# Retention's float32 products replaced by high and low part products, with GpSimd forming the low parts of the decayed operands and of the state

## The edit

Each of the 56 products becomes three one-pass matmuls on float32r parts. ScalarE copies the three decayed operands of a tile, and the state, to high parts; GpSimd subtracts for their low parts; the values get high parts on ScalarE and low parts on VectorE where VectorE copied them before. The decayed operands have one buffer instead of two. Apart from that, the softmax shares of attention are multiplied by one broadcast instruction instead of four, and the saves of x are counted on two semaphores so that the buffers of the values' high parts can lie in the space of x.

```diff
@@ TensorE, piece B
-                    pe.wait_ge(ret_sd, n + 1 + CREDIT)
-                    pe.wait_ge(ret_kd, n + 1 + CREDIT)
-                    pe.wait_ge(ret_qd, n + 1 + CREDIT)
+                    pe.wait_ge(ret_low, (2 * RT - 1) * r + 2 * c + 1)
...
-                    nc.tensor.matmul(ret_o, s_dec[:, c % 2, :], v, start=True, stop=c == 0)
+                    v = (v_hi[slot][:, c, :], v_lo[:, slot, c, :])
+
+                    def split_product(dst, j, x, first, last):
+                        w_h, w_l = dec_hi[:, j, :], dec_lo[:, j, :]
+                        nc.tensor.matmul(dst, w_h, x[0], start=first, stop=False)
+                        nc.tensor.matmul(dst, w_h, x[1], start=False, stop=False)
+                        return nc.tensor.matmul(dst, w_l, x[0], start=False, stop=last)
+
+                    split_product(ret_o, 1, v, True, c == 0)
                     if c > 0:
-                        nc.tensor.matmul(ret_o, q_dec[:, c % 2, :], (state_s if c == RT - 1 else state_p)[:, :],
-                                         start=False, stop=True)
-                    nc.tensor.matmul(ret_dl, k_dec[:, c % 2, :], v, start=True, stop=True).then_inc(ret_B, 1)
+                        split_product(ret_o, 0, (state_hi[:, :], state_lo[:, :]), False, True)
+                    split_product(ret_dl, 2, v, True, True).then_inc(ret_B, 1)
@@ ScalarE
+            def v_high(e, h):
+                act.wait_ge(v_t, 2 * h + e + 1)
...
+                dst = v_hi[h % 2][:, :, e * P:(e + 1) * P]
+                nc.scalar.activation(dst[:, 0:RT - 1, :], att[:, 0:512].rearrange("p (r n) -> p r n", n=P), ACT.Copy)
+                nc.scalar.activation(dst[0:DEC, RT - 1, :], att[0:DEC, SEQ:SEQ + P], ACT.Copy).then_inc(v_hi_ready, 1)
...
             def state_piece(piece, c, r):
+                n = 5 * r + c
+                if piece == "A":
+                    act.wait_ge(ret_sd, n + 1 + CREDIT)
+                    act.wait_ge(ret_kd, n + 1 + CREDIT)
+                    nc.scalar.activation(dec_hi[:, :, :], dec[:, :, :], ACT.Copy).then_inc(ret_high, 1)
+                elif piece == "B" and c < RT - 1:
+                    act.wait_ge(ret_state, n + 1 + CREDIT)
...
+                    nc.scalar.activation(state_hi[:, :], (state_s if c == RT - 2 else state_p)[:, :], ACT.Copy
+                                         ).then_inc(ret_high, 1)
@@ VectorE
-                    for j in range(GROUP):
-                        ins = nc.vector.tensor_scalar(prob[0:nq, j, k0:k1], prob[0:nq, j, k0:k1], den[0:nq, j:j + 1], None,
-                                                      ALU.mult)
-                    ins.then_inc(att_prob, 1)
+                    width = k1 - k0
+                    shares = den[0:nq, :].rearrange("p (j o) -> p j o", o=1).to_broadcast([nq, GROUP, width])
+                    nc.vector.tensor_tensor(prob[0:nq, :, k0:k1], prob[0:nq, :, k0:k1], shares, ALU.mult
+                                            ).then_inc(att_prob, 1)
...
+                dve.wait_ge(v_hi_ready, 2 * h + e + 1)
...
+                nc.vector.tensor_tensor(dst[:, 0:RT - 1, :], att[:, 0:512].rearrange("p (r n) -> p r n", n=P),
+                                        high[:, 0:RT - 1, :], ALU.subtract)
@@ GpSimd
             def ret_piece(piece, c, r, slot):
                 n = 5 * r + c
-                if piece == "A" and c < RT - 1:
-                    stage_k(c + 1, r, slot)
+                if piece == "A":
+                    if c < RT - 1:
+                        stage_k(c + 1, r, slot)
+                    if c > 0:
+                        pool.wait_ge(ret_high, (2 * RT - 1) * r + 2 * c)
+                        nc.gpsimd.tensor_tensor(state_lo[:, :], (state_s if c == RT - 1 else state_p)[:, :],
+                                                state_hi[:, :].bitcast(F32), ALU.subtract).then_inc(ret_low, 1)
+                    pool.wait_ge(ret_high, (2 * RT - 1) * r + 2 * c + 1)
+                    nc.gpsimd.tensor_tensor(dec_lo[:, :, :], dec[:, :, :], dec_hi[:, :, :].bitcast(F32), ALU.subtract
+                                            ).then_inc(ret_low, 1)
```

More of the change, by code:

```diff
@@ L428, in encoder_layer @@
         ck_row = place("ck_row", [P, P])
+        state_hi = place("state_hi", [P, RV], F32R, at=cursor[0])
         k_row = place("k_row", [P, 2, P])
@@ L440, in encoder_layer @@
         kr = place("kr", [P, 2, PADROWS])
-        vr = place("vr", [P, 2, RT, RV])
+        v_lo = place("v_lo", [P, 2, RT, RV], F32R)
+        v_end = d_at + slab - RT * RV * 4
+        v_hi = [place("v_hi0", [P, RT, RV], F32R, at=v_end - RT * RV * 4), place("v_hi1", [P, RT, RV], F32R, at=v_end)]
         gr_at = cursor[0]
@@ L446, in encoder_layer @@
         rk_st = place("rk_st", [P, 2, P])
-        q_dec = place("q_dec", [P, 2, P])
-        s_dec = place("s_dec", [P, 2, P])
-        k_dec = place("k_dec", [P, 2, P])
+        dec_hi = place("dec_hi", [P, 3, P], F32R)
+        dec = place("dec", [P, 3, P], at=cursor[0])
+        dec_lo = place("dec_lo", [P, 3, P], F32R)
+        q_dec, s_dec, k_dec = (dec[:, n, :] for n in range(3))
         o_norm = place("o_norm", [P, 2, RV])
@@ L455, in encoder_layer @@
         grstd = place("grstd", [P, 1])
+        state_lo = place("state_lo", [P, RV], F32R)
         split_at = (nc.sbuf_usable_end - 3 * slab) // 32 * 32
@@ L565, in encoder_layer @@
         att_t0, att_t1, att_pv, att_out = sem("att_t0"), sem("att_t1"), sem("att_pv"), sem("att_out")
-        ret_kst, ret_qd, ret_A, ret_sd, ret_kd = (
-            sem("ret_kst"), sem("ret_qd"), sem("ret_A"), sem("ret_sd"), sem("ret_kd"))
+        ret_high, ret_low, v_hi_ready = sem("ret_high"), sem("ret_low"), sem("v_hi_ready")
+        x_saved_v = sem("x_saved_v")
+        ret_kst, ret_A, ret_sd, ret_kd = (
+            sem("ret_kst"), sem("ret_A"), sem("ret_sd"), sem("ret_kd"))
         ret_B, ret_state, ret_mom, ret_grstd, ret_norm, ret_C, ret_gated = (
@@ L582, in encoder_layer @@
         tf_sum, tf_hi, tf_lo, wd_added = sem("tf_sum"), sem("tf_hi"), sem("tf_lo"), sem("wd_added")
-        gate_ready, u3_ready, f_ready, f_hi, f_lo = (
-            sem("gate_ready"), sem("u3_ready"), sem("f_ready"), sem("f_hi"), sem("f_lo"))
+        gate_ready, f_ready, f_hi, f_lo = (
+            sem("gate_ready"), sem("f_ready"), sem("f_hi"), sem("f_lo"))
         res_parked, proj_parked, back_in, res_done = sem("res_parked"), sem("proj_parked"), sem("back_in"), sem("res_done")
@@ L589, in encoder_layer @@
         dve_top, dve_rot, dve_ret, dve_y = sem("dve_top"), sem("dve_rot"), sem("dve_ret"), sem("dve_y")
-        act_passed, dve_passed, pool_passed = sem("act_passed"), sem("dve_passed"), sem("pool_passed")
+        passed = sem("passed")
         CREDIT = 1
@@ L1282, in settled @@
             def settled():
-                act.sem_inc(act_passed, 1)
+                act.sem_inc(passed, 1)
             act.dma_start(ident, table_in[:, T_ID:T_ID + P]).then_inc(ident_in, 16)
@@ L1380, in head_job @@
                     nc.scalar.activation(tb[:, :], zt[:, a, :], ACT.Sigmoid).then_inc(sg_ready, 1)
-            def state_piece(piece, c, r):
+            def v_high(e, h):
+                act.wait_ge(v_t, 2 * h + e + 1)
+                if e == 0:
+                    act.wait_ge(x_saved_v, 16 * 3)
+                    if h > 0:
+                        act.wait_ge(x_saved, 16 * (KD - 3))
+                        act.wait_ge(ret_B, 5 * (h - 1) + CREDIT)
+                dst = v_hi[h % 2][:, :, e * P:(e + 1) * P]
+                nc.scalar.activation(dst[:, 0:RT - 1, :], att[:, 0:512].rearrange("p (r n) -> p r n", n=P), ACT.Copy)
+                nc.scalar.activation(dst[0:DEC, RT - 1, :], att[0:DEC, SEQ:SEQ + P], ACT.Copy).then_inc(v_hi_ready, 1)
+            def state_piece(piece, c, r):
+                n = 5 * r + c
[5 more added lines that the diff above has]
+                    act.wait_ge(ret_state, n + 1 + CREDIT)
+                    if c == 0 and r == 0:
+                        act.wait_ge(out_done, 16 * 6)
+                    if c == RT - 2:
+                        act.wait_ge(state_in_s, 16 * (r + 1))
+                    nc.scalar.activation(state_hi[:, :], (state_s if c == RT - 2 else state_p)[:, :], ACT.Copy
+                                         ).then_inc(ret_high, 1)
                 if piece == "A" and c == 1:
@@ L1388, in state_piece @@
                                   ).then_inc(state_in_s, 16)
-                elif piece == "B" and c >= RT - 2:
+                if piece == "B" and c >= RT - 2:
                     out, st, done = ((r_p, state_p, state_p_out), (r_s, state_s, state_s_out))[c - (RT - 2)]
@@ L1393, in state_piece, with pieces @@
                     act.dma_start(out[0, 0, span(r, 1)].rearrange("a d e -> d (a e)"), st[:, :]).then_inc(done, 16)
-            def pieces(place, b, r):
+            def pieces(place, b, r, h=None):
                 for kind, piece, c in PLACES[place]:
@@ L1400, in pieces @@
```

(41 more changed lines are left out.)

## What the kernel has to compute

```python
def retention_block(state, q, k, v, log_g):
    ...
    s = jnp.einsum('blhd,bmhd->bhlm', q, k) * decay
    intra = jnp.einsum('bhlm,bmhe->blhe', s, v)
    cross = jnp.einsum('blhd,bhde->blhe', q, state) * jnp.exp(log_g[None, :] * (n[:, None] + 1.0))[None, :, :, None]
    k_dec = jnp.exp(log_g[None, :] * (float(L) - 1.0 - n[:, None]))
    new_state = (jnp.exp(log_g * float(L))[None, :, None, None] * state
                 + jnp.einsum('blhd,blhe,lh->bhde', k, v, k_dec))
    return new_state, intra + cross
...
o_r = head_group_norm(o_r).reshape(B, L, RET_HEADS * RET_VALUE_DIM).astype(x.dtype) * jax.nn.silu(g_r)
```

## The kernel as it stood

| what | value |
|---|---|
| time, median of 3 runs | 968.54 us (968.25 to 969.1) |
| the profiled execution's own time | 968.38 us |
| its span in the trace | 966.6 us |
| TensorE busy | 959.1 us (99%), 7191 matmuls |
| VectorE busy | 625.5 us (65%) |
| ScalarE busy | 475.5 us (49%) |
| GpSimd busy | 156.1 us (16%) |
| chain that ended last | TensorE 98%, VectorE 1% |
| granted TensorE clock, 108 to 312 us | 1.00 |
| the same stretch, busy shares | VectorE 0.61 to 0.71, ScalarE 0.37 to 0.42, GpSimd 0.13 to 0.20 |

### Profiler output for the unedited kernel

One profiled execution on the slowest core, in us unless ns is written; L12 is line 12 of the kernel. 1 busy time (PEld: TensorE's weight loads), 2 busy tenths in 40 slices (PEclk: granted clock), 3 DMA queues, 4 the chain that ended last, 5 costly groups with the idle time before them and its releaser, 6 DMA issues.

```text
span 966.6 us, 19195 instructions
## 1 busy us (share of the span) xinstructions
PE 959.1 (99%) x7191; PEld 941.0 (97%) x7191; DVE 625.5 (65%) x1279; ACT 475.5 (49%) x919; POOL 156.1 (16%) x222
## 2 busy tenths in 40 slices
PE   8999999999999999999999999999999999999998
PEld 8999999999999999999999999999999999999998
DVE  6554676757655644345549677788778977755772
ACT  5333533434243522222546467776767767644352
POOL 2123212112110000000001202223222322230000
PEclk9999999999999999999999999999999999999999
DMA  8534211222222222344702637768876787776211
GB/s 218 151 114 136 81 54 56 66 77 61 67 71 67 77 77 86 89 125 141 215 22 61 221 113 165 170 135 178 187 172 133 170 180 169 172 221 202 88 49 51
DMA packets 178025, 118.11 MB, mean 122 GB/s; under 512 B 16224, under 2 KB 167168, under 8 KB 177680
## 3 DMA queue, kind: packets, MB, share of 16 engines
q1 hardware_dynamic: 160192, 79.19, 28.7%
q0 software_dynamic: 15856, 36.07, 17.5%
q10 hardware_dynamic: 1888, 1.64, 0.6%
HBM read 86.79 MB, written 10.75 MB: 101 GB/s over the span
## 4 chain that ended last, share of the span: by engine, by line
PE 98%; DVE 1%; DMA 0%; ACT 0%; issue 0%; SPq 0%; DVEq 0%; ACTq 0%
PE acc L793 38%; PE acc L1070 13%; PE acc L1071 13%; PE acc L1072 13%; PE small L1070 4%; PE small L1072 4%; PE small L1071 4%; PE small L939 1%; PE small L985 1%; PE small L956 1%; PE small L989 1%; PE small L948 1%; PE small L987 1%; PE acc L901 1%; PE small L970 1%; PE small L1248 1%
## 5 line engine op out<-in xcount | busy, mean ns | idle before, releaser
L793 PE MATMUL acc<-xh,whi 128*128 128x288 f32 x720 | 158.8, 302 | 0.6 <-DVE xl L1857 0.4
L1280 ACT ACTIVATE whi<-raw 128x1024 fp32r<-128x1024 f32 (+1 forms) x60 | 60.1, 1001 | 196.9 <-PE acc L793 195.9
L793 PE MATMUL acc<-xh,wlo 128*128 128x288 f32 x720 | 153.4, 294 | 0.0
L793 PE MATMUL acc<-xl,whi 128*128 128x288 f32 x720 | 153.4, 294 | 0.0
L793 PEld LDWEIGHTS acc<-xh,whi 128*128 128x128 f32 x720 | 114.0, 188 | 6.2 <-issue 4.7
L793 PEld LDWEIGHTS acc<-xh,wlo 128*128 128x128 f32 x720 | 115.0, 188 | 0.0
L793 PEld LDWEIGHTS acc<-xl,whi 128*128 128x128 f32 x720 | 114.9, 188 | 0.0
L1070 PE MATMUL acc<-yh,whi 128*128 128x288 f32 x380 | 112.9, 297 | 0.0
L1072 PE MATMUL acc<-yh,wlo 128*128 128x288 f32 x380 | 112.0, 295 | 0.0
L2759 POOL DMA_DIRECT2D wlo<-raw x80 | 69.1, 864 | 240.6 <-ACT wlo L1508 229.9
L1840 DVE TENSOR_TENSOR wlo<-raw,whi 128x1024 fp32r<-128x1024 f32 (+1 forms) x62 | 71.8, 1158 | 44.3 <-ACT whi L1280 43.4
(11 more groups left out here) (384 smaller groups left out, 2451.6 us busy)
## 6 DMA issues: line engine op xcount, KB each, us to landing
raw<-in_w_in SPq DMA_DIRECT2D x91, 256.0 KB, 3.2
wlo<-raw POOLq DMA_DIRECT2D x56, 256.0 KB, 4.2
raw<-in_w_ffn_gate SPq DMA_DIRECT2D x44, 256.0 KB, 3.5
raw<-in_w_ffn_up SPq DMA_DIRECT2D x44, 256.0 KB, 4.0
raw<-in_w_ffn_down SPq DMA_DIRECT2D x40, 192.0 KB, 3.4
res<-x_scratch POOLq DMA_DIRECT2D x16, 288.0 KB, 4.4
wlo<-raw POOLq DMA_DIRECT2D x24, 192.0 KB, 3.9
raw<-in_w_branch_ret SPq DMA_DIRECT2D x16, 256.0 KB, 3.0
```

The source lines that it names most:

```text
L793: ins = nc.tensor.matmul(acc[:, a, hf, 0:HALF], w[:, s, at:at + P], x(k)[:, hf * HALF:(hf + 1) * HALF], start=first and n == 0 and m == 0, ...
L1280: nc.scalar.activation(whi[:, s, 0:n], raw[:, s, 0:n], ACT.Copy).then_inc(hi_ready, 1)
```

## On the chip

New time over old: 1.0032, so close to no change.

The kernel with the change takes 971.71 us (median of 9 runs, 970.23 to 974.3) against 968.67 us (9 runs, 968.25 to 969.1): the ratio is 1.0032, with a 95% interval of 1.0023 to 1.0041. It is slower by 3.0 us. The profiled execution took 971.84 us, with a span of 970.0 us.

What follows compares the result with a forecast made beforehand. TensorE was taken to bound the kernel in retention, with operand preparation staying hidden. Of 4.3 us saved over 56 products most was expected to be kept: 964.5 us, range 962.0 to 967.3 us.

Steps and rivals of the forecast that it cites:

- The saving: On TensorE in retention: three one-pass matmuls take 0.354 us against 0.43 us a product, saving 4.3 us over 56.
- VectorE is off the path: In retention: VectorE does not bound the time, so the single multiplication of softmax shares only frees an engine off the path.
- the margin at the first tile: First tile of a head: copy and subtraction end near 163.9 us, before TensorE starts the product at 164.54 us.
- The subtraction's price: GpSimd's subtraction for the low parts, at a head's first tile: about 1.0 us, going by 1.46 us for 576 columns.
- Freeing VectorE by one multiplication instead of four: Softmax shares of attention: the single multiplication frees VectorE, which is off the path; no size given.
- The way to a slower time: First tile's low parts 1 us late in four heads, 0.15 us at 16 other tiles: 6.4 us lost, near 970.6 us; slower 0.08.

## Afterwards

### Why the prediction was wrong

The main cause of the measured outcome is GpSimd's subtractions on VectorE's path: with all of them left out, and everything else of the change kept, the kernel took 967.71 us instead of 971.71 us, and with only the first of each head left out 968.02 us. Between the same two matmuls of TensorE around the stretch of retention it took 208.39 us before, 210.14 us with the change and 206.34 us with the change but no subtraction. So 1.75 us of the slower time arose in that stretch, where 4.3 us were to be saved; 1.4 us more lies behind it and is not explained (below), and 0.3 us was there before the stretch began.

**The saving: right.** Three one-pass matmuls for one float32 product were put at 0.354 us against 0.43 us, 4.3 us over 56 products. Nine such matmuls took 1.06 us in the trace, 0.354 us a product.

**"VectorE is off the path", and the margin at the first tile: wrong, and this is the step that failed.** The margin was looked for only at the product that takes the new low parts: 0.6 us at the first tile of a head, a few us at the later ones. At the later tiles TensorE indeed never waited for them. At the first tile it did, in three heads, and the tightest place was elsewhere: VectorE's queue also holds the low part of the next weight tile, and in the trace before that ended at 169.83 us for a unit starting at 169.97 us. That gap of 0.14 us is what TensorE also needed after a low part that it waited for (0.15 us), so nothing was to spare, though VectorE is only 65% busy over the span. The change made VectorE 1.68 us later there, in three heads. From matmul start to matmul start, those heads lost 1.32 us at the unit that needs this low weight part and 0.51 us at the first product (0.15 us of it the saving of two products that was not kept); 5.5 us in all. The two are not separate costs: with the softmax shares multiplied by four instructions again the loss at the first product was gone, and the one at the unit rose to 1.5 us. Two smaller losses, 0.20 us at the transposes of one head's values and 0.42 us at the scores of the sample rows, fall where the values now pass through ScalarE and then VectorE; their cause was not tested. The sum is 6.2 us lost against 4.3 us saved, +1.9 us, where the stretch shows +1.75 us. The last head lost nothing at the first two places: no rotary product runs beside it.

**The subtraction's price: right alone, wrong in its place.** About 1.0 us was forecast; the median is 1.01 us. Beside VectorE's multiplication of the softmax shares the first one took 2.05 us, ended at 166.11 us instead of the 163.9 us forecast (TensorE itself was 1.2 us later by then), and pushed GpSimd's rotary product onto VectorE's, 1.73 us instead of 0.76. The Trainium skill's page "SBUF — State Buffer", section "SBUF: two separate sides", says that VectorE and GpSimd share one pair of ports under an exclusive lock, and that of a VectorE operation with two inputs in SBUF and a GpSimd operation that reads SBUF whichever starts first holds the pair for its whole instruction while the other waits. These traces agree: each slowed operation ends about its own length after the end of the other engine's, which had started first: the subtraction 0.88 us after (alone 1.01 us), VectorE's rotary product 0.62 us (alone 0.76 us), the low weight part 1.08 us (alone 1.21 us).

**ScalarE's swap, behind its new copy: a smaller part.** With no subtraction TensorE still lost about 0.55 us in each of three heads at the low weight part. With the swap of the rotary product moved ahead on ScalarE as well, about 0.25 us, and the kernel took 966.72 us, 2.0 us less than before. With the subtractions kept, moving the swap gained nothing: 971.63 us. That the new copy had delayed the swap, by 0.41 us, is read from the trace; no run left the copy out.

**Freeing VectorE by one multiplication instead of four: no help.** Putting the four back gave 970.41 us, 1.3 us less, not more; the engines then took their turns in another order.

**The way to a slower time.** Low parts 1 us late at the first tile, and GpSimd's rotary work held up and VectorE's later tiles with it, was named as the way to the other side, with 970.6 us, and given 8%. The engines were the right ones and the place was not: the loss came around the first tile of three heads, and none at the other 16 tiles. It was thought unlikely because no margin of VectorE was read. That 970.6 us lies near the measured time is partly luck, since 1.4 us of the measured time arose behind retention.

**What stays open: about 1.4 us behind retention.** From the matmul behind retention to the end of the span it took 651.55 us before and 652.98 us with the change. In the FFN, the feed-forward part, TensorE waited 1.2 us for one of GpSimd's accumulating transfers, which had no such wait before. These are the transfer's landing times, first before, then after (min, median, max over 80).

```profile
DMA to landing us min/median/max: 2.9/4.1/5.5
```

```profile
DMA to landing us min/median/max: 3.0/4.0/6.3
```

The late one was issued at 754.04 us and landed in 5.8 us; its counterpart before landed in 4.1 us. An instruction transfer ran within 2 us of it, and none did before. The same transfer was waited for in three of the five variants' traces: 0.9 us without any subtraction, 1.7 us with the swap first, 1.3 us with both. The other two, without the first subtraction of each head and with four multiplications, have no such wait. So it does not hang on the subtractions. Whether it comes and goes between executions of one kernel no trace shows, but the times of the kernel with the change spread by 4.1 us against 0.85 us before. That the instruction transfer is the reason was not tested, and it is not enough by itself: the transfer issued at 745.51 us in the same trace had one 1.3 us after its issue and landed in 3.05 us.

### What to carry to other kernels

When work is put on an engine that looks idle, look for what it shares with a busy one, and for the next thing that the busy one owes the bottleneck: here the margin to read was the gap between the end of VectorE's low weight part and the matmul that reads it, not the 65% of its busy share. A gap as short as the one that a real wait leaves (0.14 against 0.15 us) is no margin. GpSimd at 16% was not free room, since its two-input operations and VectorE's held each other up wherever they met. A saving on the bottleneck is only kept if every engine that feeds it has the slack for the preparation; otherwise the work has to go where it meets neither.

### What the runs showed of the hardware

- A GpSimd subtraction of 384 columns took 1.00 to 1.02 us alone and up to 2.05 us beside VectorE operations in SBUF; VectorE's product of 576 columns took 0.75 us alone and 1.73 us beside GpSimd's.
- VectorE's operations with a scalar operand give way as well: four multiplications of 256 columns took 3.08 us with two GpSimd operations among them, and in the trace before the first of the second head's four, beside GpSimd's rotary product, took 1.21 us and the others 0.34 us. Between such instructions GpSimd gets its turn early: its subtraction took 1.18 us there, and 2.05 us behind one long instruction.
- TensorE started the matmul that waited for VectorE's low weight part 0.15 us after that part's end, in the trace with the change and in four variants.
- A one-pass float32r matmul of 256 columns with a new weight tile each time steps on by 0.118 us, one of 288 columns by 0.133 us, and a float32 product of 256 columns by 0.43 us.
